# Token norms through one value a token, with residual additions and opening work in another order

**Profile.** How to read it: one execution, slowest core, us unless ns; L and a number is a source line. 1 busy time by engine, 2 the same in 40 slices (tenths; PEclk the granted TensorE clock), 3 DMA queues, 4 the chain that set the end, 5 groups by cost and what they waited for, 6 DMA issues and landing times.

```text
span 2367.8 us, 39712 instructions
## 1 busy us (share of the span) xinstructions
PE 2222.2 (94%) x17498; PEld 1749.6 (74%) x17498; DVE 1168.0 (49%) x2177; ACT 514.5 (22%) x1086; POOL 157.4 (7%) x180
## 2 busy tenths in 40 slices
PE   6999779997989999898999999999999999999998
PEld 3444578885478887776565666889988877788998
DVE  1364543444065554554545545278542353227884
ACT  3233532221010000000434434100002133302200
POOL 0003011221000000000111211100000000000000
PEclk8999889999999999999999999999999899999999
DMA  7122012111112235452212212334445422233443
GB/s 293 72 71 71 18 38 74 74 74 38 53 72 89 89 116 207 178 196 72 72 71 71 89 54 74 122 143 170 162 140 197 158 91 90 72 127 140 167 172 125
DMA packets 38100, 260.65 MB, mean 110 GB/s; under 512 B 4631, under 2 KB 6183, under 8 KB 7336
## 3 DMA queue, kind: packets, MB, share of 16 engines
q1 hardware_dynamic: 34416, 248.83, 29.0%
q10 hardware_dynamic: 2616, 6.11, 0.7%
q0 software_dynamic: 896, 3.18, 0.4%
HBM read 256.49 MB, written 1.08 MB: 109 GB/s over the span
## 4 chain that ended last, share of the span: by engine, by line
PE 50%; DVE 1%; ACT 0%; issue 0%; DVEq 0%; ACTq 0%
PE pairs L302 14%; PE pairs L1557 10%; PE pairs L180 10%; PE pairs L2498 4%; PE bank L302 3%; PE pairs L1686 1%; PE pairs L2452 1%; PE bank L1595 1%; PE bank L1660 1%; PE bank L2432 1%; PE bank L1650 1%; PE bank L1625 1%; PE bank L513 0%; PE bank L1634 0%; PE bank L2408 0%; PE bank L1652 0%
## 5 line engine op out<-in xcount | busy, mean ns | idle before, releaser
L180 PE MATMUL pairs<-h_sb,ring_sb 128*128 128x512 f32 (+1 forms) x1008 | 345.2, 503 | 13.4 <-DVE h_sb L1525 6.0
L180 PEld LDWEIGHTS pairs<-h_sb,ring_sb 128*128 128x128 f32 x1008 | 194.7, 194 | 162.6 <-issue 140.3
L1557 PE MATMUL pairs<-h_sb,ring_sb 128*128 128x512 f32 (+1 forms) x784 | 264.8, 493 | 6.8 <-ACT h_sb L546 6.8
L1557 PEld LDWEIGHTS pairs<-h_sb,ring_sb 128*128 128x128 f32 x784 | 147.5, 191 | 113.7 <-issue 103.0
L302 PE MATMUL pairs<-mid 128*128 128x128 f32 (+1 forms) x1232 | 182.0, 303 | 0.0
L302 PEld LDWEIGHTS pairs<-mid 128*128 128x128 f32 x1232 | 166.7, 193 | 8.4 <-issue 0.2
L322 DVE TENSOR_TENSOR mid<-ring_sb 128x512 f32<-128x512 f32 (+1 forms) x98 | 66.9, 682 | 155.4 <-DMA ring_sb<-weights 96.6
L180 PE MATMUL pairs<-big,ring_sb 128*128 128x256 f32 (+1 forms) x576 | 121.7, 376 | 3.4 <-DVE one L2622 2.8
L302 PE MATMUL pairs<-h_sb,ring_sb 128*128 128x128 f32 (+1 forms) x736 | 109.4, 304 | 14.9 <-ACT h_sb L546 11.2
L180 PEld LDWEIGHTS pairs<-big,ring_sb 128*128 128x128 f32 x576 | 108.3, 211 | 16.5 <-DVE one L2622 3.2
L302 PEld LDWEIGHTS pairs<-h_sb,ring_sb 128*128 128x128 f32 x736 | 99.1, 198 | 21.7 <-issue 16.4
(11 more groups left out here) (462 smaller groups left out, 3506.8 us busy)
## 6 DMA issues: line engine op xcount, KB each, us to landing
ring_sb<-weights SPq DMA_DIRECT2D x237, 1024.0 KB, 4.8
x_sb<-tokens ACTq DMA_DIRECT2D x1, 2048.0 KB, 12.2
mid<-bias_table POOLq DMA_DIRECT2D x1, 1536.0 KB, 7.9
const_table<-consts ACTq DMA_DIRECT2D x1, 1410.0 KB, 7.1
mid<-bias_table POOLq DMA_DIRECT2D x1, 1024.0 KB, 12.9
out<-x_sb ACTq DMA_DIRECT2D x4, 256.0 KB, 2.2
lora_w<-lora ACTq DMA_DIRECT2D x1, 512.0 KB, 15.6
vec_table<-vectors SPq DMA_DIRECT2D x1, 285.0 KB, 22.1
```

Of the source, the lines that this page charges most:

```text
L180: last = pe.matmul(out, w[:, k, c, :], rhs(j * kt + k), start=(j == 0 and k == 0), stop=(j * kt + k == k_end - 1))
L1557: ins = pe.matmul(m.pairs[:, at % 2, c, 0:T], w[:, k, c, :], m.h[:, k, TOK - T:TOK], start=(k == 0), stop=(k == 7))
```

**Timings so far.**

| | before |
|---|---|
| time, median of 3 runs | 2365.26 us (2364.72 to 2370.28) |
| profiled execution, its own time | 2369.64 us |
| its span | 2367.8 us |
| granted TensorE clock, mean | 0.972 of full speed |
| PE busy | 2222.2 us (94%), 17498 instructions |
| DVE busy | 1168.0 us (49%) |
| ACT busy | 514.5 us (22%) |
| sums of squares on TensorE, line 513 | 96 matmul records |

**Task.**

```python
def rmsnorm(x, g, eps=NORM_EPS):
    y = x * lax.rsqrt(jnp.mean(x * x, axis=-1, keepdims=True) + eps)
    return y * g

# two blocks (li = 0, 1) on 256 context and 256 latent tokens, D = 1024
hl = rmsnorm(xl, norm1_g[li]) * (1.0 + mod_l[1]) + mod_l[0]     # norm 1, also for the context
...                                                              # hybrid_mixer (li 0), ssd_mixer (li 1)
xl = xl + mod_l[2] * ol
hl = rmsnorm(xl, norm2_g[li]) * (1.0 + mod_l[4]) + mod_l[3]     # norm 2
xl = xl + mod_l[5] * sq_relu_mlp(hl, mlp_w1[li], mlp_w2[li])
...
# then norm_f, and a third block: norm_mix_2, attention in three branches, norm_ffn_2, a gated ffn
```

**Modification.** The sums over a token's 1024 features are made in two steps: DVE adds the eight slabs of squares into one (`squares_sum_dve`), and TensorE multiplies each block of 128 tokens of it by a single column of ones (`norm_sums_pe`), which leaves one value a token, tokens on the partitions. Root and reciprocal act on that 128x4 (or 128x2) tile, and TensorE spreads the result over all partitions by a product with the identity (`norm_rows_pe`); DVE then scales `x` by it straight from PSUM. In the MLP's down products the additions to `x` now stand ahead of the last weight sums of the group; for the three other output products the weight sums of the next run, formerly after the loop, are called at the last group, where `first(g)` runs ahead of the additions. In the opening the order of the conditioning halves on PE and ACT is changed. The diff leaves out the calls in the other stages, which follow the same pattern.

```diff
@@ -506,33 +506,40 @@
         square_act(s, m, 2 * g + 1, t0, t1, places)
-def mean_square_pe(s, m, k, squared):
-    pe, sem = s.eng, s.sem
-    pe.wait_ge(sem["squares"], s.next("squares"))
-    x = squared(k)
-    ins = pe.matmul(m.bank[:, 0, 0:x.shape[-1]], m.const("ones"), x, start=(k == 0), stop=(k == DK - 1))
-    if k == DK - 1:
-        ins.then_inc(sem["mean_sq"], s.one("mean_sq"))
-def residual_pe(s, m, name, rhs, T, squared, k_end=None, after=None, seven=None):
+def residual_pe(s, m, name, rhs, T, k_end=None, seven=None):
     for g in range(DK // 2):
         if seven:
             seven(g)
         else:
-            product_group_pe(s, m, name, g, rhs, T, k_end=k_end, after=after)
-        if g:
-            mean_square_pe(s, m, 2 * g - 2, squared)
-            mean_square_pe(s, m, 2 * g - 1, squared)
-    mean_square_pe(s, m, DK - 2, squared)
-    mean_square_pe(s, m, DK - 1, squared)
-def norm_root_act(s, m, t0, t1):
+            product_group_pe(s, m, name, g, rhs, T, k_end=k_end)
+def norm_sums_pe(s, m, total):
+    pe, sem = s.eng, s.sem
+    pe.wait_ge(sem["sq_total"], s.next("sq_total"))
+    for j in range(total.shape[-1] // P):
+        ins = pe.matmul(m.bank[:, 0, j:j + 1], total[:, j * P:j * P + P], m.const("ones")[:, 0:1], start=True, stop=True)
+    ins.then_inc(sem["mean_sq"], s.one("mean_sq"))
+def norm_rows_pe(s, m, T):
+    pe, sem = s.eng, s.sem
+    pe.wait_ge(sem["root_out"], s.next("root_out"))
+    for j in range(T // P):
+        ins = pe.matmul(m.bank[:, 0, j * P:j * P + P], m.col_root[:, j:j + 1].broadcast_to([P, P]), m.const("ident"),
+                        start=True, stop=True)
+    ins.then_inc(sem["root_rows"], s.one("root_rows"))
+def norm_root_act(s, m, T):
     act, sem = s.eng, s.sem
     act.wait_ge(sem["mean_sq"], s.next("mean_sq"))
-    act.activation(m.root[:, t0:t1], m.bank[:, 0, 0:t1 - t0], ACT.Sqrt, bias=m.eps(0), scale=1.0 / D) \
+    act.activation(m.col_root[:, 0:T // P], m.bank[:, 0, 0:T // P], ACT.Sqrt, bias=m.eps(0), scale=1.0 / D) \
         .then_inc(sem["root"], s.one("root"))
...
@@ -548,17 +555,34 @@
         ins.then_inc(sem["h_ready"], s.one("h_ready"))
-def norm_root_dve(s, m, t0, t1):
+def squares_sum_dve(s, m, ks, squares):
+    dve, sem = s.eng, s.sem
+    for k in ks:
+        dve.wait_ge(sem["squares"], s.next("squares"))
+        if k == 0:
+            continue
+        if k > 1:
+            dve.wait_ge(sem["dve_step"], s.made("dve_step"))
+        ins = dve.tensor_tensor(squares(0), squares(0), squares(k), ALU.add)
+        if k < DK - 1:
+            ins.then_inc(sem["dve_step"], s.one("dve_step"))
+        else:
+            ins.then_inc(sem["sq_total"], s.one("sq_total"))
+def norm_root_dve(s, m, T):
     dve, sem = s.eng, s.sem
     dve.wait_ge(sem["root"], s.next("root"))
-    dve.reciprocal(m.root[:, t0:t1], m.root[:, t0:t1]).then_inc(sem["dve_step"], s.one("dve_step"))
-    dve.wait_ge(sem["dve_step"], s.made("dve_step"))
+    dve.reciprocal(m.col_root[:, 0:T // P], m.col_root[:, 0:T // P]).then_inc(sem["root_out"], s.one("root_out"))
+    dve.wait_ge(sem["root_rows"], s.next("root_rows"))
 def norm_dve(s, m, t0, t1, parts, meanwhile=None):
     dve, sem = s.eng, s.sem
-    norm_root_dve(s, m, t0, t1)
-    root = m.root[:, None, t0:t1].broadcast_to([P, 2, t1 - t0])
+    norm_root_dve(s, m, t1 - t0)
+    root = m.bank[:, 0:1, 0:t1 - t0].broadcast_to([P, 2, t1 - t0])
     if meanwhile:
         meanwhile()
     for k in range(0, DK, 2):
...
@@ -580,9 +604,9 @@
 def plain_norm_dve(s, m, gain):
     dve, sem = s.eng, s.sem
-    norm_root_dve(s, m, CTX, TOK)
+    norm_root_dve(s, m, SEQ)
     for k in range(DK):
-        dve.scalar_tensor_tensor(m.h[:, k, CTX:TOK], m.x[:, k, CTX:TOK], gain[:, k:k + 1], m.root[:, CTX:TOK],
+        dve.scalar_tensor_tensor(m.h[:, k, CTX:TOK], m.x[:, k, CTX:TOK], gain[:, k:k + 1], m.bank[:, 0, 0:SEQ],
                                  ALU.mult, ALU.mult).then_inc(sem["h_rest"], s.one("h_rest"))
...
@@ -604,21 +627,20 @@
         .then_inc(sem["dve_step"], s.one("dve_step"))
     dve.wait_ge(sem["dve_step"], s.made("dve_step"))
     dve.wait_ge(sem["mean_sq"], s.next("mean_sq", TWO_NORMS))
-    dve.tensor_scalar(m.root[:, 0:SEQ], m.bank[:, 0, SEQ:TOK], 1e-6, None, ALU.mult) \
+    dve.tensor_scalar(m.col_root[:, 0:2], m.bank[:, 0, 2:4], 1e-6, None, ALU.mult) \
         .then_inc(sem["dve_step"], s.one("dve_step"))
     dve.wait_ge(sem["dve_step"], s.made("dve_step"))
-    dve.tensor_tensor(m.root[:, 0:SEQ], m.root[:, 0:SEQ], m.bank[:, 0, 0:SEQ], ALU.add) \
+    dve.tensor_tensor(m.col_root[:, 0:2], m.col_root[:, 0:2], m.bank[:, 0, 0:2], ALU.add) \
         .then_inc(sem["scaled"], s.one("scaled"))
-    norm_root_dve(s, m, 0, SEQ)
+    norm_root_dve(s, m, TOK)
     for k in range(DK):
-        dve.scalar_tensor_tensor(m.h[:, k, CTX:TOK], m.x[:, k, CTX:TOK], m.both_gains[:, k:k + 1], m.root[:, 0:SEQ],
+        dve.scalar_tensor_tensor(m.h[:, k, CTX:TOK], m.x[:, k, CTX:TOK], m.both_gains[:, k:k + 1], m.bank[:, 0, 0:SEQ],
                                  ALU.mult, ALU.mult).then_inc(sem["h_rest"], s.one("h_rest"))
-    norm_root_dve(s, m, SEQ, TOK)
     dve.wait_ge(sem["h_rest"], s.made("h_rest"))
     for k in range(DK):
-        dve.scalar_tensor_tensor(m.x[:, k, CTX:TOK], m.x[:, k, CTX:TOK], m.vec("norm_f")[:, k:k + 1],
-                                 m.root[:, SEQ:TOK], ALU.mult, ALU.mult) \
-            .then_inc(sem["dve_step"], s.one("dve_step"))
+        ins = dve.scalar_tensor_tensor(m.x[:, k, CTX:TOK], m.x[:, k, CTX:TOK], m.vec("norm_f")[:, k:k + 1],
+                                       m.bank[:, 0, SEQ:TOK], ALU.mult, ALU.mult)
+        ins.then_inc(sem["dve_step"], s.one("dve_step"))
     dve.wait_ge(sem["dve_step"], s.made("dve_step"))
...
@@ -639,12 +661,11 @@
         if first:
             first(g)
         if seven:
-            run, n = RUN_AT[name, g, 0]
+            run, tile = RUN_AT[name, g, 0]
             for j in range(SHAPE_OF[name][1] - 1):
-                sums_dve(s, m, run, n + j + 2)
+                sums_dve(s, m, run, tile + j + 2)
             pair = m.h[:, 2 * g:2 * g + 2, :] if name == "mlp0_down" else m.joined[g % 2]
             join_dve(s, m, name, g, quarters(pair), "sums_joined")
-            sums_dve(s, m, run, n + SHAPE_OF[name][1] + 1)
         for c in range(2):
             for n, a, b in segs:
                 t = pair[:, c, a - segs[0][1]:b - segs[0][1]]
...
@@ -658,6 +679,10 @@
                 ins.then_inc(sem["dve_emptied"], s.one("dve_emptied"))
             else:
                 ins.then_inc(sem["x_ready"], s.one("x_ready"))
+        if squares and g:
+            squares_sum_dve(s, m, (2 * g - 2, 2 * g - 1), squares)
+        if seven:
+            sums_dve(s, m, run, tile + SHAPE_OF[name][1] + 1)
     if seven:
         for g in range(SHAPE_OF[name][0]):
...
@@ -665,6 +690,8 @@
     else:
         product_empty(s, m, name, add)
     dve.wait_ge(sem["dve_emptied"], EMPTIED_BEFORE[name] + SHAPE_OF[name][0])
+    if squares:
+        squares_sum_dve(s, m, (DK - 2, DK - 1), squares)
...
@@ -701,8 +728,11 @@
         pe.wait_ge(sem["hidden"], 16 * li + 4 * (j + 1))
     if li:
-        residual_pe(s, m, down, None, T, lambda k: m.h[:, k, :], seven=lambda g: seven_group_pe(
-            s, m, down, g, lambda j: (halves(m.big_hidden(T), 8 * j, 4), m.hidden_terms[j]), before=arrived))
+        for g in range(4):
+            seven_group_pe(s, m, down, g, lambda j: (halves(m.big_hidden(T), 8 * j, 4), m.hidden_terms[j]),
+                           before=arrived)
+        norm_sums_pe(s, m, m.h[:, 0, :])
+        norm_rows_pe(s, m, TOK)
         return
     def conditions(n, last):
...
@@ -710,15 +740,12 @@
             ada_turn_pe(s, m, 1, n - 1)
         if last and n < ADA1_AFTER:
             ada_rows_pe(s, m, 1, n)
-        if last and n == 13:
-            pe.wait_ge(sem["mods_copied"], 2 * ADA_HALVES)
-            for k in range(6):
-                mean_square_pe(s, m, k, lambda k: m.h[:, k, :])
     for g in range(4):
         seven_group_pe(s, m, down, g, lambda j: down0_inputs(m, 4 * g + j), before=arrived, between=conditions)
-    for k in (6, 7):
-        mean_square_pe(s, m, k, lambda k: m.h[:, k, :])
+    pe.wait_ge(sem["mods_copied"], 2 * ADA_HALVES)
+    norm_sums_pe(s, m, m.h[:, 0, :])
+    norm_rows_pe(s, m, TOK)
 def down0_act(s, m):
...
@@ -1485,7 +1513,9 @@
     ins.then_inc(sem["y_roots"], s.one("y_roots"))
     pe.matmul(m.pair4[:, 0, :], m.g_up[:, 0:P], m.gd, start=True, stop=True).then_inc(sem["gate_up"], s.one("gate_up"))
     pe.wait_ge(sem["mix_out"], s.next("mix_out"))
-    residual_pe(s, m, "hy_out", lambda k: m.h[:, k, :], TOK, lambda k: m.x_squared[:, k, :])
+    residual_pe(s, m, "hy_out", lambda k: m.h[:, k, :], TOK)
+    norm_sums_pe(s, m, m.x_squared[:, 0, :])
+    norm_rows_pe(s, m, TOK)
 def rwkv_out_act(s, m):
...
@@ -1523,7 +1553,8 @@
     dve.wait_ge(sem["gate_up"], s.next("gate_up"))
     y = m.h[:, 0:4, :]
```

(60 more changed lines are left out.)

**Outcome.** New time over old: 0.9954, so close to no change.

| | before | after |
|---|---|---|
| median (lowest to highest), 5 runs each | 2368.03 us (2364.72 to 2370.28) | 2355.68 us (2353.13 to 2361.05) |
| ratio | | 0.9954, 95% interval 0.9937 to 0.997 |
| span of the profiled execution | 2367.8 us | 2353.7 us |
| PE busy | 2222.2 us | 2202.5 us |

The account below looks back on a forecast made before the run. The prediction took TensorE's products as the bound, with TensorE idle while norms finish. Its terms, -15.5 + 3 + 8 - 4.5 = -9 us and some tenths more in the first MLP, gave 2355.5 us, between 2347 and 2362.

Parts of the forecast that it names:

- The stream: Ones-products between TensorE's product groups in the mixer's output, both MLPs and two other products go: about 15.5 us less.
- The chains: Norms between products: new ones give nothing or cost 1 us each in three; weight sums ahead of additions add 8 us.
- the second term: In three norms the weight sums' four operations now precede the last additions: 2.75 us each, 8 us in all.
- The opening: Before the first product: weight tile 5 to 6 us earlier, less 1.5 us for the spreading product, so 4.5 us gained.
- The strongest way to slower: TensorE resumes at half pace, six norms each cost several microseconds more, opening stays transfer-bound: about 2373 us; chance of slower 0.04.

**Why the forecast time came true and most of its reasons did not.**

**The main cause of the 12 us** is the order of VectorE's work in the first MLP's down product, a part of the change that the prediction did not price. In that product TensorE also makes the second block's conditioning, half by half, and ScalarE must copy each result out of PSUM before TensorE may write the next. Before, such a copy stood in program order on ScalarE behind squares, the squares waited for additions to x, and the additions for weight sums that waited for a weight tile; TensorE needed the copy and waited 4.74 and 4.37 us, and ran on at half its pace for 1.6 us more each time. With the additions alone put ahead of the weight sums the old kernel took 2356.13 us, the whole change 2355.68 us, and the old kernel 2368 us. With that move undone in the changed kernel it took 2369.42 us, ratio 1.0005 to before. The link that mattered is ScalarE's order: with VectorE untouched and only the squares written later on ScalarE, the old kernel took 2357.33 us. All of it lies in the order in which one engine's stream was written. The Trainium skill ("Trainium Architecture — The Big Picture", Inside one NeuronCore) says that each engine runs an instruction stream of its own and that they meet only in semaphores; this trace agrees, and shows its price: an operation ready at 926.3 us ran at 936.07.

**What the rest of the change is worth.** The changed kernel with only the first weight sums of the other three runs put back behind the sum of squares took 2350.18 us (2346.53 to 2351.4). The old kernel with only the additions moved took 2356.13 us (2354.31 to 2359.76). The two differ in the norms and the opening alone, so these are worth 6.0 us together, where the prediction had 15.5 - 3 + 4.5 = 17 us. The moved weight sums cost 5.5 us (2350.18 against 2355.68), where it had 8. So the rest nearly cancels, and the kernel with the move of the additions undone shows nothing of it (ratio 1.0005, 0.9995 to 1.0014).

**The stream: 15.5 us off TensorE by the wide ones-products.** This step was over-sized. The 6.0 us are what the stream gave less the 7 us by which the new norms lengthen the chains, with 1.6 us of opening, so by an estimate from these three the stream gave some 11 to 12 us. Where it can be followed: the first MLP is shorter by 4.6 us with the norms than without (433.51 against 428.89 us, additions first in both), near the 5.2 us of its 12 records. In the second MLP 3.4 us were counted and the stage is 0.3 us shorter (206.87 against 206.60 us). There the ones-products had stood where TensorE waits for the four operations that join a group's sums. The timeline of before has them at a group's end, and that of after has a wait there, twice, 0.86 and 0.85 us:

```profile
1706.57 1.88 PE L513 MATMUL bank<-h_sb,const_table 128*128 128x512 f32 x4
```

```profile
1689.37 1.16 PE L302 MATMUL bank<-big,ring_sb 128*128 128x128 f32 x8 [0.85 <-DVE mid L386]
```

Removing 1.72 us of work there bares 0.86 us of waiting. The rest of the difference in the second MLP, and why in the profiled pair neither the second mixer nor the attention stage is shorter by its 1.7 us, stays open.

**The chains: 3 us more by the norms, 8 us more by weight sums ahead of the additions.** 11 us were forecast and 12.4 measured, and the mechanism of the second term was right, but the split was not. With the weight sums put back behind the sum of squares the chains together are still 7.1 us longer than before: 1.7 us at the mixer, 1.5 us at each of the two narrow norms, 2.4 us at the double norm ahead of the third block, and nothing behind the first MLP. The prediction had at most 1 us in each of three norms. The weight sums were taken at 3 x 2.75 us and give 5.3 us back by the traces and 5.5 by the medians (2350.18 us). They give back less than their length, as in the two narrow norms the reciprocal then waits 1.5 us for their end.

**The opening: 4.5 us earlier.** Measured 0.7 us in the profiled pair, and 1.6 us over three traces of each opening (first product at 48.94, 49.50 and 48.67 us before, 48.25, 47.05 and 47.10 after). The step that failed is that the weight tile sets the end: in the changed kernel the last conditioning half did not wait for a tile at all. It, the turns (the small products that bring a half's result onto the partitions) and the spreading product ran at half pace on TensorE, for the sixteen wide records that had brought it to full pace were gone. In the kernel before one turn took 1.05 us at 34.85 us and the next 1.87 us at 41.56 us, and the windows show the clock granted then (the column ahead of the DMA share), 2.4 GHz and 1.2 GHz:

```profile
30.00:35.00 5.00, 5.00 (x75) 2.99 (x74) 3.35 (x1) 2.03 (x6) 0.00 (x0) 1.00 0.54 177
...
40.00:45.00 5.00, 4.64 (x30) 3.42 (x23) 0.00 (x0) 0.56 (x2) 0.00 (x0) 0.50 1.00 423
```

With five wide products put ahead of them in the changed kernel a turn took 0.95 us instead of 1.87, and the scaling started at 41.88 us, 4.5 us ahead of before. The Trainium skill ("TensorE: Matmul & The Clock Gate", Part 1) says that the slower clock is the default and that work on the array lifts it; these turns agree (0.95 us behind wide products, 1.87 us without them).

**The strongest way to slower** named half pace during the norms. It is there: the granted clock over the mixer's chain was 0.94 before (645 to 662 us) and 0.62 after (645 to 658 us). But the steps that run in it are short, and the next product was granted no less in its first 10 us (0.76 before, 0.81 after). The chains grew by 12.4 us together, 5.3 of them by the weight sums, not by several us in each of the six norms for this reason.

So the time of 2355.5 us, 0.2 us from the median, is luck: a sum of errors that cancel. An unseen stall gave about 12 us and the moved weight sums cost 2.5 us less than forecast; against them norms and opening gave 11 us less. What was left, a change forecast 2.6 us too small (-9.8 against -12.35), was hidden by the starting point: the forecast began at a median of 2365.26 us for the kernel before, and its median beside the changed kernel was 2368.03.

**What to carry to other kernels.**

When an operation moves in one engine's stream, list what stands behind it there and who waits for that; a copy of 0.18 us that is stuck behind a waiting square cost TensorE some 6 us here (4.74 of waiting and 1.61 at half pace). Look for it at the rows of the busiest engine whose idle time is put down to "issue", and ask what the semaphore ahead of them counts. Work taken out of a busy engine counts only where nothing else waits in its place, and work that the next stage needs belongs into the gap of a chain, not at its head. And where undoing one part of a change brings the old time back, the other parts may still be worth something: here a gain of 6.0 us and a cost of 5.5 us lay hidden in that nothing, and putting the costly part right gave 2350.18 us, the fastest kernel here.

**What the runs showed of the hardware.**

TensorE's pace in a stretch of small steps depends on what ran before: 5.48 us of wide products whose result nobody uses made the steps behind them quick enough to end 3.8 us sooner. VectorE scaled two 128x512 slabs from PSUM as fast as from SBUF (1.21 us at 659.05 after, 1.22 us at 662.96 before).
